# Down projection of a two-layer encoder step: the 48 products of a tile ordered by token half instead of by channel block

## The diff under test

A new helper issues the three products of one channel block for one token half. `down_tile` now runs all eight channel blocks of the first half, then all eight of the other. The waits for the hidden blocks stay where a block is first used, which is now in the first half. `last_tile`, the up pairs, and the other products keep their order, and so do the instructions of all other engines.

```diff
+            def half_products(t, lhs, k, a, first, last, hi_mov, lo_mov):
+
+                for n, (w, mov) in enumerate(((w_hi, hi_mov), (w_hi, lo_mov), (w_lo, hi_mov))):
+                    ins = M(acc[t % 2][:, a, :], lhs(w), mov[:, k, a * HALF:(a + 1) * HALF],
+                            start=first and n == 0, stop=last and n == 2)
+                return ins
+
...
-                    for k in range(KT):
-                        if i == 0:
-                            pe.wait_ge(s_hid, hid0 + 8 * g + k + 1)
-                        lhs = lambda w: w[:, (slot_m + i) % 2, k * P:(k + 1) * P]
-                        ins = products(tile_m + i, lhs, k, k == 0, k == KT - 1, hid_h, hid_l)
+                    for a in range(2):
+                        for k in range(KT):
+                            if i == 0 and a == 0:
+                                pe.wait_ge(s_hid, hid0 + 8 * g + k + 1)
+                            lhs = lambda w: w[:, (slot_m + i) % 2, k * P:(k + 1) * P]
+                            ins = half_products(tile_m + i, lhs, k, a, k == 0, k == KT - 1, hid_h, hid_l)
                     ins.then_inc(s_tile, 1)
```

## What the kernel has to compute

```python
D_MODEL = 1024
D_FF = 4 * D_MODEL
...
    x = x + mix @ w_out
    u = rmsnorm(x, g2) @ w_up
    x = x + jnp.square(jax.nn.relu(u)) @ w_down
```

## Where the time went without the edit

| | |
|---|---|
| median of three runs | 1341.34 us (1340.82 to 1341.54) |
| span of the profiled execution | 1339.7 us |
| PE busy | 1322.1 us, 99% of the span, 10083 matmuls |
| weight loads (PEld) | 1287.0 us, 96%, 10083 |
| DVE busy | 918.3 us, 69% |
| ACT busy | 617.3 us, 46% |
| mean granted clock of TensorE | 0.998 |

### Profiler output for the unedited kernel

One profiled execution on the slowest core, in us unless ns is written; L12 is line 12 of the kernel. 1 busy time (PEld: TensorE's weight loads), 2 busy tenths in 40 slices (PEclk: granted clock), 3 DMA queues, 4 the chain that ended last, 5 costly groups with the idle time before them and its releaser, 6 DMA issues.

```text
span 1339.7 us, 24739 instructions
## 1 busy us (share of the span) xinstructions
PE 1322.1 (99%) x10083; PEld 1287.0 (96%) x10083; DVE 918.3 (69%) x1455; ACT 617.3 (46%) x1046; POOL 63.4 (5%) x52
## 2 busy tenths in 40 slices
PE   7999999999999999999999999999999999999998
PEld 7999898999999999999999989989999999999998
DVE  7767787789476486476666777877974845846744
ACT  6333334478347156166242333355861742732833
POOL 0000001000000000000610000010000000000032
PEclk9999999999999999999999999999999999999999
DMA  8221120132223232222252221202223322322422
GB/s 238 74 85 60 63 53 32 48 95 95 95 64 126 64 94 94 70 87 94 83 120 69 64 76 52 64 32 80 67 92 95 95 95 64 94 94 63 126 64 72
DMA packets 115631, 110.28 MB, mean 82 GB/s; under 512 B 18830, under 2 KB 109398, under 8 KB 115414
## 3 DMA queue, kind: packets, MB, share of 16 engines
q1 hardware_dynamic: 110256, 105.06, 25.9%
q10 hardware_dynamic: 5286, 3.97, 1.0%
HBM read 105.21 MB, written 3.81 MB: 81 GB/s over the span
## 4 chain that ended last, share of the span: by engine, by line
PE 88%; DVE 6%; ACT 3%; issue 1%; DMA 0%; SPq 0%; ACTq 0%; DVEq 0%
PE psum L1655 56%; PE psum L1960 7%; PE psum L1962 7%; PE psum L1961 7%; PE psum L1708 1%; DVE z L1232 1%; PE psum L1797 1%; PE psum L1917 1%; PE psum L1864 1%; PE psum L1908 1%; ACT w_hi L538 1%; PE psum L1828 1%; PE psum L1824 1%; PE psum L1858 1%; PE psum L1815 0%
## 5 line engine op out<-in xcount | busy, mean ns | idle before, releaser
L1655 PE MATMUL psum<-hid_h,w_hi 128*128 128x288 f32 x1232 | 267.3, 299 | 0.0
L1655 PE MATMUL psum<-hid_h,w_lo 128*128 128x288 f32 x1232 | 263.8, 296 | 0.0
L1655 PE MATMUL psum<-hid_l,w_hi 128*128 128x288 f32 x1232 | 263.6, 296 | 0.0
L1655 PEld LDWEIGHTS psum<-hid_h,w_hi 128*128 128x128 f32 x1232 | 198.2, 189 | 0.7
L1655 PEld LDWEIGHTS psum<-hid_h,w_lo 128*128 128x128 f32 x1232 | 198.4, 189 | 0.0
L1655 PEld LDWEIGHTS psum<-hid_l,w_hi 128*128 128x128 f32 x1232 | 198.3, 189 | 0.0
L1655 PE MATMUL psum<-xh,w_hi 128*128 128x288 f32 x800 | 178.1, 304 | 2.2 <-ACT x L583 1.9
L1540 DVE TENSOR_TENSOR tmp<-psum,rms 128x576 f32<-128x576 f32 x63 | 47.7, 757 | 188.4 <-PE psum L1655 188.3
L1655 PE MATMUL psum<-xh,w_lo 128*128 128x288 f32 x800 | 171.7, 296 | 0.0
L1655 PE MATMUL psum<-xl,w_hi 128*128 128x288 f32 x800 | 171.5, 296 | 0.0
L770 ACT ACTIVATE w_hi<-stage 128x1024 fp32r<-128x1024 f32 x64 | 67.8, 1059 | 220.7 <-PE psum L1655 219.8
(11 more groups left out here) (339 smaller groups left out, 2634.9 us busy)
## 6 DMA issues: line engine op xcount, KB each, us to landing
stage<-in_w_up SPq DMA_DIRECT2D x32, 1024.0 KB, 5.5
stage<-in_w_down SPq DMA_DIRECT2D x32, 1024.0 KB, 5.0
stage<-in_w_in SPq DMA_DIRECT2D x18, 1024.0 KB, 5.2
stage<-in_w_in SPq DMA_DIRECT2D x16, 256.0 KB, 4.5
stage<-in_w_out SPq DMA_DIRECT2D x8, 512.0 KB, 6.3
stage<-in_w_out SPq DMA_DIRECT2D x4, 1024.0 KB, 4.9
z<-in_x_prompt SPq DMA_DIRECT2D x4, 512.0 KB, 5.9
out<-z SPq DMA_DIRECT2D x3, 512.0 KB, 2.7
```

Of the source, the lines that this page charges most:

```text
L1655: ins = M(acc[t % 2][:, a, :], lhs(w), mov[:, k, a * HALF:(a + 1) * HALF], start=first and n == 0, stop=last and n == 2)
```

## On the chip

Run time went up by 0.68%.

The changed kernel takes 1350.75 us (median of 4 runs, 1350.51 to 1350.87). The kernel before took 1341.17 us beside it (4 runs, 1340.82 to 1341.54). The ratio is 1.0068, with a 95% interval of 1.0056 to 1.0079. The forecast was 1350.4 us. The profiled execution took 1350.86 us, with a span of 1349.1 us.

The account below looks back on a forecast made before the run. PE's instruction stream was taken to bound the kernel. From 1341.3 us, pauses for block 7 add 11.6 us and the better pace saves 2.5 us, giving 1350.4 us, range 1346.2 to 1353.7 us.

Parts of the forecast that it names:

- The bound: Whole kernel: PE's stream sets the time, busy 1322.1 of 1339.7 us; nothing later would swallow a new pause.
- the two terms: Down tiles: pauses for block 7 add 11.6 us; the better pace of 63 tiles saves 2.5 us.
- The pause: Tile 0 of each group: PE waits for block 7's low rest, 1.55 us in six groups, 1.14 us in two.
- The three parts of the restart: After DVE ends: 0.05 us to the weight load, 0.02 us to its product, 0.22 us to the next product.
- Block 6: Tile 0: block 6 is written before it is wanted, with 0.2 us to spare, so it causes no pause.
- The pace: Down tiles: consecutive products to one bank take 6.36 us a tile against 6.40, saving 2.5 us over 63 tiles.
- The clock: Rival, tile 0: the matrix engine falls to half its clock after each pause, 23 us more, about 1374 us; chance 4%.
- The other side: Rival, tile 0: block 7 arrives in time after all, only the better pace is left, 1338.8 us; chance 7%.

Follow-up runs that it names:

- the one without the pause: Changed kernel with tile 0 of each group put back in the old order, the other 55 tiles by halves; 1339.53 us, ratio 0.9983 to the kernel before.
- the one without the half order elsewhere: Changed kernel with only tile 0 of each group by halves, the 55 others in the old order; 1349.86 us, ratio 1.0067 to the kernel before.

## Afterwards

### Why the prediction was right, point by point

**The bound.** PE's stream sets the time, and nothing later takes a pause back. By the traces tile 0, from its first product to that of tile 1, grew from 6.39 to 7.90 us in six groups and from 6.60 to 7.71 us in two: 6 x 1.51 + 2 x 1.11 = 11.3 us (less the better pace of these tiles, which is in it). The 55 other tiles give back 55 x 0.04 = 2.2 us. That is 9.1 us of the span's 9.4. The other 0.3 us lie ahead of everything that was changed: the first tile 0 starts at 334.47, and at 334.12 before, and the waits at the start for the first input and for `x` are longer in this execution: 5.6 and 2.3 us above, against 1.9 for `x` and this row before:

```profile
PE psum L1721 <- DMA z<-in_x_sample: 5.1, 1, 5.1
```

The forecast had no term for this, and it is about what the forecast missed by (1350.75 against 1350.4). Two experiments confirm the two terms apart: the one without the pause, by its time, and the one without the half order elsewhere, by its pauses.

**The pause.** Predicted 1.55 and 1.14 us, measured 1.54 and 1.14. The three parts of the restart taken from two other places of the program held here: 0.06 us from DVE's end to the product, then 0.23 us to the next. A wait against a register did not cost more than one against a constant: six of the eight pauses fall into two kinds of code, the loop and the unrolled last group, and are equal to 0.01 us.

**Block 6.** Its 0.2 us of cover were enough; PE's timeline has no gap ahead of its products.

**The pace.** 6.36 us a tile was predicted and measured. The reason given, that products go to one bank instead of two in turn, is not what the runs show: three in turn gain nothing, and one half runs at 131.5 ns and the other at 133.4 in either order. The number came out because the last tile of the kernel before had the same halves in the same order: the rows were the right ones, and the cause given for them was not. There was luck in it too: other runs took products at 130.0 ns in some stretches, with no cause found, and the changed kernel's profiled execution had no such stretch. The claim that its gain lies between 0 and 4.8 us was too narrow: the old order alone has been seen at 130.0 and at 133.3 ns.

**The clock.** The granted clock stays at its level of 2.4 GHz across the pause (stretch of 4 us around it: PE, PEld, DVE, ACT and POOL busy, granted clock, DMA share, GB/s):

```profile
627.00:631.00 4.00, 2.72 (x21) 2.49 (x20) 0.76 (x1) 1.21 (x2) 0.00 (x0) 1.00 0.08 24
```

The products behind it stand 0.13 us apart, and the granted clock reads 1.00 around the other seven pauses too. The rival was not baseless, though: at the start of the same execution the clock does fall. PE waits 2.26 us for `x` there and starts again at 13.16; soon two products take 0.48 us, as in the earlier trace rows:

```profile
13.16 0.50 PE L1655 MATMUL psum<-xh,w_hi 128*128 128x288 f32 x2 [2.26 <-ACT x L583]
...
14.16 0.68 PE L1655 MATMUL psum<-xh,w_hi 128*128 128x288 f32 x2
14.64 0.68 PE L1655 MATMUL psum<-xl,w_hi 128*128 128x288 f32 x2
```

The stretch before that start and the one behind it (same columns) show PE busy for 0.40 of 2.50 us and then a granted clock of 0.50, the level of 1.2 GHz:

```profile
10.50:13.00 2.50, 0.40 (x4) 0.16 (x2) 1.91 (x5) 2.47 (x5) 0.00 (x0) 1.00 1.04 377
14.00:17.00 3.00, 3.00 (x15) 2.98 (x15) 2.71 (x4) 2.87 (x5) 0.00 (x0) 0.50 1.10 409
```

What the prediction took from the Trainium skill's page "TensorE: Matmul & The Clock Gate", section "HAM oscillation — how this bites in real kernels", speaks less for the rival than the prediction made of it: the waits that the section tells of are for a DMA, and longer than the bursts of about 2 us between them. The eight new pauses leave the array empty for 1.3 us at most, and none of them brought the clock down. No run here has a longer one in the middle of a full stream.

**The other side.** Block 7 came no earlier (4.15 us after the first product, 4.16 before), so the rival had no ground. But its outcome is what the order gives once block 7 is asked for late: 1339.3 to 1339.6 us, 2.3 to 2.4 us below the kernel before.

### What to carry to other kernels

When the order of work on an engine that is always busy is changed, list for each operand the time it is wanted and the time its last writer ends; a wait that shows no time today can have only 1.4 us of cover, as here, and a reordering that asks for its operand 2.8 us sooner turns the difference into a pause, once per group. The cure need not undo the change: one block moved behind others of the same tile kept all of the gain. And a stretch of the same trace that already runs in the new order prices the rest, with no theory of why.

### What the runs showed of the hardware that was not expected

Matmuls of 128x288, each with its own weight load, run at several steady paces at the same granted clock, by tile means: 133.3 ns (halves in turn), 130.0 ns (the same order, in some stretches of some executions), 131.5 and 133.4 ns (one half at a time), and 133.3 to 135 ns (first, other | other, first). In the old order a pace once taken lasts through the seven tiles of a group. None is the 122.5 ns that the formula of the Trainium skill's page "TensorE: Matmul & The Clock Gate", section "Back-to-back issue gap", gives for 288 columns (an estimate from that page). The section offers that formula for an isolated product, which the prediction left out; for streams of products with a weight load each, such as this one, it gives 131 ns, but for 512 columns. Here 288 columns take that long. The 130.0 ns would be worth up to 55 x 0.16 = 8.8 us in this kernel; no version that takes it every time was found.
